# Projections of a decoder trunk in 32-bit floats: three products of high and low parts, or one plain product

## The chip, the core and the metric

The kernel runs on one core of one Trainium2 chip. The metric is the device time of one execution in microseconds (us). TensorE does the matrix products, ScalarE (ACT) and VectorE (DVE) the elementwise work, GpSimd (POOL) masks and a few loads, and SyncE (SP) issues nearly all loads of weights. Each engine runs its own instructions in program order and waits on semaphores for the others.

## The reference

A trunk of two layers over 256 tokens of width 1024, all in 32-bit floats. Layer 0 is a gated DeltaNet (chunked delta rule with a triangular solve for each head), layer 1 sparse attention with three branches over a shared K/V. Each layer ends in a SwiGLU of hidden width 2816 and a gated input embedding.

```python
for i in range(N_A):
    mix = gated_deltanet(rms_norm(h, mix_pre_norm[i]), gdn_w_in[i], ..., gdn_w_out[i])
    h = h + rms_norm(mix, mix_post_norm[i])
    h = channel_and_ple(h, i)
k_cmp, v_cmp, k_slc, v_slc, k_win, v_win = nsa_shared_kv(h, kv_norm, kv_w, cmp_pos, cmp_w1, cmp_w2)
for i in range(N_A, DEPTH):
    mix = nsa_attention(rms_norm(h, mix_pre_norm[i]), nsa_w_qg[j], nsa_w_o[j], k_cmp, ...)
    h = h + rms_norm(mix, mix_post_norm[i])
    h = channel_and_ple(h, i)

def channel_and_ple(h, i):
    f = swiglu(rms_norm(h, ffn_pre_norm[i]), ffn_w_in[i], ffn_w_out[i])
    h = h + rms_norm(f, ffn_post_norm[i])
    return h + (p[i] @ ple_w_in[i]) * jax.nn.sigmoid(h @ ple_w_gate[i])
```

Every `@` with a weight matrix is a "projection" here. With 256 tokens each weight is used little, and about 130 MB of weights pass through once.

## The kernel before

The weights are cut into units of at most 128x2048 floats (1 MB), and the units stand in one list of stages: `qkv` (16 units), `z` (8), `gout` (8), `fin0` (22), `fout0` (12), `pin0` (2), `gate0` (4), `kv` (6), `q` (4), `wo` (4), `fin1` (22), `fout1` (12), `pin1` (2), `gate1` (4). SyncE loads unit after unit. In `qkv` the loads go into a ring of six places, from then on into two places of `w_raw`.

Each unit is split before it is used. ACT copies `w_raw` to `w_hi`, which has a reduced 32-bit type (`fp32r`) that keeps fewer bits (L1098; by quarters L1235 in the delta stage and L1522 in attention). DVE then writes `w_lo` = `w_raw` - `w_hi` (L1561, L1731, L2127). The activations are split in the same way, ACT to `x_hi` and DVE to `x_lo` (L1594), one item waiting for the other engine's. A projection's product is then three matmuls of these reduced parts, hi*hi, hi*lo and lo*hi, added in PSUM.

Projections have two shapes. In `stage_unit` (`qkv`, part of `kv`, `q`) a 128x128 piece of the weights is stationary and 256 tokens stream past (L474 to L476). In `token_products` (all other stages) a 128-token piece of the activations is stationary and 512 columns of the weights stream past (L490 to L492). What is not a projection uses plain 32-bit matmuls before and after the change: transposes (L469), the sums of squares of the heads (L608), the delta rule's decay matrices (L678) and its solve (L705, L723), and the scores and outputs of attention (L984, L1024).

The order of work around the change is written out by hand. In the delta stage (four groups of four heads, `delta(j)`), TensorE puts a quarter of a `z` unit (`z_part`) into each level of the solve, and ACT and DVE split that quarter just ahead of it. In a SwiGLU block, TensorE takes two units and four transposes, ACT does silu and the copies, DVE the products with the gate. `unit_done` tells when TensorE has used a unit up, `lo_done` when it is split.

Of the kernel before, what the change touches and what calls it, by code (L numbers as in the profile page):

```python
# [5 lines left out]
P = 128  # L6
T = 256
# [20 lines left out]
F32R = mybir.dt.float32r  # L28
# [17 lines left out]
RING = 6  # L46
RING_OFF = 160


FLIPPED = ("gate0", "kv", "q", "wo", "fin1", "fout1", "pin1")  # L50


def place(stage, q):

    if stage.startswith("pin"):
        return 1 if stage in FLIPPED else 0
    return 1 - q if stage in FLIPPED else q
# [11 lines left out]
def build(nc, x, p, mix_pre_norm, mix_post_norm, ffn_pre_norm, ffn_post_norm, gdn_w_in, gdn_conv_w, gdn_a_log,  # L69
          gdn_dt_bias, gdn_o_norm, gdn_w_out, kv_norm, kv_w, cmp_pos, cmp_w1, cmp_w2, nsa_w_qg, nsa_w_o,  # L70
          ffn_w_in, ffn_w_out, ple_w_in, ple_w_gate, out):
    with ExitStack() as ctx:
# [19 lines left out]
        with nc.sbuf_tensor("o_split", [P, 32, T], F32R) as osplit:  # L92
            pass
        qkvT = sb("qkvT", [P, 32, T])
        rpre = sb("rstd_pre", [P, T])
        phl = sb("p_hi_lo", [P, 4, T], F32R)
# [19 lines left out]
        wtok = sb("w_small_split", [P, 2, KD, 5 * 16], F32R)  # L116
# [23 lines left out]
        with nc.sbuf_tensor("big", [P, 2 * KF, T], F32R) as big:  # L140
            pass
        gdn = sb("gdn", [P, 12800])

# [19 lines left out]
        wba = ar(KD, 2 * HV)  # L163
        wgt = ar(KD, 3 * NH)
# [66 lines left out]
        landed = [sem("landed0"), sem("landed1")]  # L231
        ring = landed + [sem(f"ring{i}") for i in range(2, RING)]
        S = {}
        for name in ("wt_act wt_dve hi_done lo_done hi_first lo_first unit_done x_in x_in1 w_first vec0_in vec_in small_in gain_in "
                     "cst_pool cst_dve mixg_ps mixg_sb xn_act xn_dve xt_ps h_ready "
                     "h_sq sq_ready root_done rpost_done xhi_done xlo_done vec_ps vec_sb pre_root rcol_done rb_ps rpre_done "
# [3 lines left out]
                     "y_ps y_sb t_ps t_sb ap_sb wp_sb zq_hi zq_lo hi_half wq_hi mk_dve p0_act mx0_dve z_ps w_upd u_ps vn_sb fv_sb s_ps s_sb ks_ps r1_sb o_ps o_sb o_sq on_dve on_root on_rec ot_sb "  # L240
                     "ot_ps ohi_done olo_done zs_sb "
                     "sg_done hid_done fhi_done flo_done pt_ps phi_done plo_done sgm_done "
# [27 lines left out]
        def o_low(head):  # L270

            j, n = divmod(head, 4)
            return 2 * j + n if n < 2 else HK + 2 * j + n - 2
# [6 lines left out]
        def ring_count(u):  # L280
            return 32 * (u // RING) + (16 if u % RING == 0 else 32)

# [1909 lines left out]
```

## Time and profile before

| | |
|---|---|
| runs shown | 969.92 us median of 3 (969.77 to 970.2) |
| profiled execution, its own time | 970.94 us |
| its span, first to last instruction | 968.9 us |
| instructions in the profile | 14299 |
| TensorE busy | 925.4 us (96%) |
| DVE busy | 583.3 us (60%) |
| ACT busy | 519.7 us (54%) |
| HBM read | 136.45 MB |

In the rows of the profile PE is TensorE's matmul, PEld its load of a stationary operand (which lies under the matmul before), and a letter q behind an engine's name means its queue. L490 is line 490 of the kernel before. The span and its own time differ by 2.0 us that lie around the instructions. Since matmuls are pipelined, a record's duration is not what it costs in a stream: the cost is the distance from one start to the next.

### The profile page before, as it was taken

Reading aid. Unit: us, or ns where it says so; the run is one execution under the profiler, and the core shown is the slowest. Engines: PE = TensorE matmul, PEld = TensorE weight load, DVE = VectorE, ACT = ScalarE, POOL = GpSimd, SP = SyncE. Lnnn points to the kernel's source line nnn. Section 1 sums busy time; section 2 is a strip of 40 time slices with the busy share of each in tenths; the row PEclk is TensorE's granted clock in tenths of the full one; section 3 lists DMA queues with packets and bytes.
Section 4 is the critical chain, followed back from the end, with each engine's and each line's share of the span. In section 5 each row is a group of like instructions: output and inputs, shape, how many; then the busy total and the mean of one; then the engine's idle time right before and its main releaser. Section 6 shows DMA issues by size and latency. Waiting matters only on the chain.

```text
span 968.9 us, 14299 instructions
## 1 busy us (share of the span) xinstructions
PE 925.4 (96%) x5437; PEld 781.1 (81%) x5437; DVE 583.3 (60%) x965; ACT 519.7 (54%) x919; POOL 23.3 (2%) x47
## 2 busy tenths in 40 slices
PE   5999989999999999999999999998889999999998
PEld 5989978797887877888887788997567788888776
DVE  5767775666566575555544666656857555554465
ACT  6554555766766446444443548245865644444352
POOL 5000000000000000000000000000000000000000
PEclk9999999999999999999999999999999999999999
DMA  9941202021112556777655654420024566565552
GB/s 320 330 138 44 88 0 88 10 78 44 45 45 90 193 166 212 236 232 240 192 175 171 208 186 154 150 88 2 1 89 141 169 191 193 174 191 176 171 187 100
DMA packets 105755, 138.30 MB, mean 143 GB/s; under 512 B 4569, under 2 KB 76514, under 8 KB 105698
## 3 DMA queue, kind: packets, MB, share of 16 engines
q1 hardware_dynamic: 103200, 130.04, 42.0%
q0 software_dynamic: 2160, 7.36, 2.1%
q8 instruction: 38, 0.62, 0.3%
q14 instruction: 19, 0.16, 0.1%
q10 hardware_dynamic: 338, 0.12, 0.0%
HBM read 136.45 MB, written 1.05 MB: 142 GB/s over the span
## 4 chain that ended last, share of the span: by engine, by line
PE 79%; ACT 10%; DVE 8%; issue 2%; ACTq 0%; DMA 0%; SPq 0%; DVEq 0%
PE ps L490 16%; PE ps L492 16%; PE ps L491 16%; PE ps L469 4%; PE ps L474 4%; PE ps L476 4%; PE ps L475 4%; DVE w_lo L1561 3%; ACT w_hi L1098 3%; PE ps L705 3%; PE ps L723 3%; PE ps L938 1%; PE ps L984 1%; ACT qkvT L1495 1%; PE ps L608 1%
## 5 line engine op out<-in xcount | busy, mean ns | idle before, releaser
L1561 DVE TENSOR_TENSOR w_lo<-w_raw,w_hi 128x2048 fp32r<-128x2048 f32 (+2 forms) x100 | 220.7, 2207 | 203.4 <-ACT w_hi L1098 203.3
L1098 ACT ACTIVATE w_hi<-w_raw 128x2048 fp32r<-128x2048 f32 (+2 forms) x100 | 184.4, 1844 | 191.0 <-PE ps L492 150.0
L490 PE MATMUL ps<-w_hi,x_hi 128*128 128x512 f32 x480 | 193.0, 402 | 7.4 <-DVE gdn L1772 2.2
L492 PE MATMUL ps<-w_hi,x_lo 128*128 128x512 f32 x480 | 187.7, 391 | 0.0
L491 PE MATMUL ps<-w_lo,x_hi 128*128 128x512 f32 x480 | 187.2, 390 | 0.0
L490 PEld LDWEIGHTS ps<-w_hi,x_hi 128*128 128x128 f32 x480 | 90.2, 188 | 29.7 <-issue 7.4
L492 PEld LDWEIGHTS ps<-w_hi,x_lo 128*128 128x128 f32 x480 | 90.1, 188 | 19.4
L491 PEld LDWEIGHTS ps<-w_lo,x_hi 128*128 128x128 f32 x480 | 90.3, 188 | 16.8
L474 PE MATMUL ps<-x_hi,w_hi 128*128 128x256 f32 x320 | 92.2, 288 | 0.3 <-DVE w_lo L1607 0.3
L475 PE MATMUL ps<-x_lo,w_hi 128*128 128x256 f32 x320 | 90.9, 284 | 0.0
L490 PE MATMUL ps<-w_hi,big 128*128 128x512 f32 x224 | 89.9, 401 | 1.0 <-DVE w_lo L1561 1.0
L476 PE MATMUL ps<-x_hi,w_lo 128*128 128x256 f32 x320 | 90.8, 284 | 0.0
L491 PE MATMUL ps<-w_lo,big 128*128 128x512 f32 x224 | 88.8, 396 | 0.0
L492 PE MATMUL ps<-w_hi,big 128*128 128x512 f32 x224 | 88.7, 396 | 0.0
L474 PEld LDWEIGHTS ps<-x_hi,w_hi 128*128 128x128 f32 x320 | 61.7, 193 | 3.5 <-issue 3.4
L475 PEld LDWEIGHTS ps<-x_lo,w_hi 128*128 128x128 f32 x320 | 61.7, 193 | 0.0
L476 PEld LDWEIGHTS ps<-x_hi,w_lo 128*128 128x128 f32 x320 | 61.7, 193 | 0.0
L1377 ACT ACTIVATE scr<-ps,rstd_col 128x256 f32<-128x256 f32 x44 | 20.6, 474 | 60.7 <-PE ps L492 60.7
L490 PEld LDWEIGHTS ps<-w_hi,big 128*128 128x128 f32 x224 | 42.2, 188 | 13.3 <-DVE w_lo L1561 3.2
L492 PEld LDWEIGHTS ps<-w_hi,big 128*128 128x128 f32 x224 | 42.2, 188 | 10.3
L491 PEld LDWEIGHTS ps<-w_lo,big 128*128 128x128 f32 x224 | 42.2, 188 | 9.7
L469 PE MATMUL ps<-ident,scr 128*128 128x128 f32 x200 | 35.2, 284 | 5.3 <-ACT scr L1181 5.3
(309 smaller groups left out, 1492.0 us busy)
## 6 DMA issues: line engine op xcount, KB each, us to landing
w_raw<-in_ffn_w_in SPq DMA_DIRECT2D x88, 512.0 KB, 4.5
w_raw<-in_ffn_w_out SPq DMA_DIRECT2D x40, 512.0 KB, 4.1
w_raw<-in_gdn_w_in SPq DMA_DIRECT2D x28, 512.0 KB, 4.8
gdn<-in_gdn_w_in SPq DMA_DIRECT2D x20, 512.0 KB, 8.8
w_raw<-in_gdn_w_out SPq DMA_DIRECT2D x16, 512.0 KB, 4.5
w_raw<-in_ple_w_gate SPq DMA_DIRECT2D x16, 512.0 KB, 4.5
w_raw<-in_kv_w SPq DMA_DIRECT2D x12, 512.0 KB, 4.4
qkvT<-in_cmp_w POOLq DMA_DIRECT2D x8, 512.0 KB, 5.3
```

Source lines behind the costliest of these rows:

```text
L469: return nc.tensor.transpose(o, i, ident[:, :])
L474: mm(o, whi[:, q, col:col + P], xh(k), start=start, stop=False, skip_group_check=True)
L475: mm(o, whi[:, q, col:col + P], xl(k), start=False, stop=False, skip_group_check=True)
L476: return mm(o, wlo[:, q, col:col + P], xh(k), start=False, stop=stop, skip_group_check=True)
L490: mm(o, hi, w_h, start=first and kk == 0, stop=False, skip_group_check=True)
L491: mm(o, hi, w_l, start=False, stop=False, skip_group_check=True)
L492: return mm(o, lo, w_h, start=False, stop=end and kk == n - 1, skip_group_check=True)
L705: last = mm(bank((4, 0)[c], 2, P)[:, n, :], a_, r, start=True, stop=True)
L723: last = mm(bank(2 + c, 2, P)[:, n, :], TTp[:, c, n, :] if v else even0[:, :], yb[:, c, n, :], start=True, stop=True)
L1098: A(whi[:, place(stage, q), c0:c0 + n], ring_raw(u) if stage == "qkv" else raw[:, q, 0:n], ACT.Copy).then_inc(S["hi_done"], 1)
L1377: A(sil[:, par, a, :], bank(2 * par + a, 2, T)[:, 0, :], ACT.Silu, scale=rcol[:, a:a + 1]).then_inc(S["sg_done"], 1)
L1561: V.tensor_tensor(wlo[:, s, c0:c0 + n], ring_raw(u) if stage == "qkv" else raw[:, q, 0:n], whi[:, s, c0:c0 + n], ALU.subtract).then_inc(S[ ...
```

## The change

Each projection is one plain matmul of 32-bit operands. `w_hi`, `w_lo`, `x_lo` and all instructions that make them are gone, and the activations are written once, in turn by ACT (even items) and DVE (odd items), without one waiting for the other. Weights go to a ring of seven places and from there straight to TensorE; SyncE waits only until TensorE has used up the unit seven back. The device loops of the SwiGLU blocks are written out. GpSimd's eight loads for the compression weights are spread over twice as many units.

```diff
-        raw = sb("w_raw", [P, 2, 8 * UW])
-        whi = sb("w_hi", [P, 2, 8 * UW], F32R)
-        wlo = sb("w_lo", [P, 2, 8 * UW], F32R)
-        xhi = sb("x_hi", [P, KD, T], F32R)
-        xlo = sb("x_lo", [P, KD, T], F32R)
+        raw = sb("w_raw", [P, RING, 8 * UW])
+        xs = sb("x_normed", [P, KD, T])
...
+        def arrived(engine, u):
+
+            engine.wait_ge(ring[u % RING], 32 * (u // RING) + (16 if u % RING == 0 else 32))
...
+                    if u >= RING:
+                        sp.wait_ge(S["unit_done"], u - RING + 1)
+                    load(stage, m)
...
-                o, col = bank(b, 2, T)[:, tile, :], k * UW + tile * P
-                mm(o, whi[:, q, col:col + P], xh(k), start=start, stop=False, skip_group_check=True)
-                mm(o, whi[:, q, col:col + P], xl(k), start=False, stop=False, skip_group_check=True)
-                return mm(o, wlo[:, q, col:col + P], xh(k), start=False, stop=stop, skip_group_check=True)
+                col = k * UW + tile * P
+                return mm(bank(b, 2, T)[:, tile, :], place(u)[:, col:col + P], x_(k), start=start, stop=stop,
+                          skip_group_check=True)
...
-                o, w_h, w_l = bank(b, NW), whi[:, q, kk * NW:(kk + 1) * NW], wlo[:, q, kk * NW:(kk + 1) * NW]
-                mm(o, hi, w_h, start=first and kk == 0, stop=False, skip_group_check=True)
-                mm(o, hi, w_l, start=False, stop=False, skip_group_check=True)
-                return mm(o, lo, w_h, start=False, stop=end and kk == n - 1, skip_group_check=True)
+                return mm(bank(b, NW), x_(k0 + kk, a), place(u)[:, kk * NW:(kk + 1) * NW], start=first and kk == 0,
+                          stop=end and kk == n - 1, skip_group_check=True)
...
-                if n >= 2:
-                    act.wait_ge(S["xlo_done"], n - 1)
+                if n % 2:
+                    return
...
-                A(whi[:, place(stage, q), c0:c0 + n], ring_raw(u) if stage == "qkv" else raw[:, q, 0:n],
-                  ACT.Copy).then_inc(S["hi_done"], 1)
...
-                V.tensor_tensor(wlo[:, s, c0:c0 + n], ring_raw(u) if stage == "qkv" else raw[:, q, 0:n], whi[:, s, c0:c0 + n],
-                                ALU.subtract).then_inc(S["lo_done"], 1)
```

On TensorE, in the first head group of the delta stage, one level of the solve with its quarter of a `z` unit (2 products) stands before the change as

```order
L469 MATMUL ps<-ident,scr 128x128 x2
L490 MATMUL ps<-w_hi,x_hi 128x512
L491 MATMUL ps<-w_lo,x_hi 128x512
L492 MATMUL ps<-w_hi,x_lo 128x512
L490 MATMUL ps<-w_hi,x_hi 128x512
L491 MATMUL ps<-w_lo,x_hi 128x512
L492 MATMUL ps<-w_hi,x_lo 128x512
L723 MATMUL ps<-gdn 128x128 x2
```

and after it as

```order
L665 MATMUL ps<-gdn,even_rows 128x128 x2
L422 MATMUL ps<-ident,scr 128x128 x2
L441 MATMUL ps<-w_raw,x_normed 128x512 x2
L665 MATMUL ps<-gdn 128x128 x2
L647 MATMUL ps<-gdn,scr 128x128 x2
```

The place and the neighbours of a product stay as they were; three matmuls have become one.

On DVE, at the start of the first SwiGLU (from the last item of the activations into the blocks of the device loop), the rows before the change are

```order
L1594 SCALAR_TENSOR_TENSOR x_lo<-ps,vectors,x_hi 128x128 x10
L1561 TENSOR_TENSOR w_lo<-w_raw,w_hi 128x2048
L1586 RECIPROCAL rstd_col<-rstd_col 128x2
L1926 SCALAR_TENSOR_TENSOR scr<-ps,rstd_col,scr 128x256 x2
L1561 TENSOR_TENSOR w_lo<-w_raw,w_hi 128x2048
```

and after it

```order
L1412 TENSOR_SCALAR x_normed<-ps,vectors 128x128 x6
L1403 RECIPROCAL rstd_col<-rstd_col 128x2
L1686 SCALAR_TENSOR_TENSOR scr<-ps,rstd_col,scr 128x256 x22
L1640 TENSOR_TENSOR scr<-ps,post_gains 128x512 x2
L1652 TENSOR_SCALAR root_bias<-sum_squares 128x2
```

The writes of `w_lo` have gone from between the gate products, and half of the activations' items are no longer DVE's.

## Rows read from the trace of the kernel before

**Rows 1.** Page, busy time of each engine (us, share of the span, instructions).
```profile
PE 925.4 (96%) x5437; PEld 781.1 (81%) x5437; DVE 583.3 (60%) x965; ACT 519.7 (54%) x919; POOL 23.3 (2%) x47
```

**Rows 2.** Page, 40 slices of 24.2 us: GB/s of the DMA.
```profile
GB/s 320 330 138 44 88 0 88 10 78 44 45 45 90 193 166 212 236 232 240 192 175 171 208 186 154 150 88 2 1 89 141 169 191 193 174 191 176 171 187 100
```

**Rows 3.** Page, the chain that ended last, by engine.
```profile
PE 79%; ACT 10%; DVE 8%; issue 2%; ACTq 0%; DMA 0%; SPq 0%; DVEq 0%
```

**Rows 4.** Waits of TensorE: who waited for whom, us in total, times, longest.
```profile
PE ps L469 <- ACT scr L1181: 5.3, 1, 5.3
PE ps L585 <- POOL cmp_mask L426: 4.7, 1, 4.7
PE ps L984 <- ACT qkvT L1495: 3.2, 5, 1.1
PE ps L1024 <- ACT qkvT L1509: 2.8, 4, 0.7
PE ps L490 <- DVE w_lo L1561: 2.3, 9, 0.4
PE ps L490 <- DVE x_lo L1594: 2.0, 2, 1.0
PE ps L490 <- issue: 1.7, 1, 1.7
PE ps L474 <- DVE w_lo L1561: 1.7, 2, 1.4
```

**Rows 5.** Costliest group of DVE by line: count, busy us, mean ns, idle before.
```profile
L1561 DVE TENSOR_TENSOR w_lo<-w_raw,w_hi 128x2048 fp32r<-128x2048 f32 (+2 forms) x100 | 220.7, 2207 | 203.4 <-ACT w_hi L1098 203.3
```

**Rows 6.** Timeline of TensorE in a SwiGLU block: start us, us, then the instruction.
```profile
399.83 0.39 PE L490 MATMUL ps<-w_hi,x_hi 128*128 128x512 f32 x1
...
404.60 0.39 PE L490 MATMUL ps<-w_hi,x_hi 128*128 128x512 f32 x1
```

**Rows 7.** Timeline of TensorE in the attention's output projection.
```profile
716.58 0.39 PE L490 MATMUL ps<-w_hi,big 128*128 128x512 f32 x1
...
718.69 0.40 PE L490 MATMUL ps<-w_hi,big 128*128 128x512 f32 x1
```

**Rows 8.** Timeline of TensorE in the query projection.
```profile
650.00 0.28 PE L474 MATMUL ps<-x_hi,w_hi 128*128 128x256 f32 x1
...
651.44 0.28 PE L474 MATMUL ps<-x_hi,w_hi 128*128 128x256 f32 x1
```

**Rows 9.** Timeline of TensorE, plain products: one of 512 columns, then two of 256.
```profile
264.80 1.02 PE L678 MATMUL ps<-gdn,tri_gt 128*128 128x512 f32 x2
...
265.66 0.38 PE L669 MATMUL ps<-qkvT 128*128 128x128 f32 x2
...
32.80 1.04 PE L608 MATMUL ps<-scr,column_selector 128*16 128x256 f32 x4
```

**Rows 10.** Groups of TensorE by line and form: count, busy us, mean ns.
```profile
L490 PE MATMUL ps<-w_hi,x_hi 128*128 128x512 f32 x480 | 193.0, 402 | 7.4 <-DVE gdn L1772 2.2 <-DVE x_lo L1594 2.0 <-DVE x_lo L1592 1.6
L490 PE MATMUL ps<-w_hi,big 128*128 128x512 f32 x224 | 89.9, 401 | 1.0 <-DVE w_lo L1561 1.0
L490 PE MATMUL ps<-w_hi,o_split 128*128 128x512 f32 x64 | 25.1, 392 | 1.7 <-issue 1.7
L891 PE MATMUL ps<-w_hi,p_hi_lo 128*128 128x512 f32 x16 | 6.4, 402 | 0.0
L474 PE MATMUL ps<-x_hi,w_hi 128*128 128x256 f32 x320 | 92.2, 288 | 0.3 <-DVE w_lo L1607 0.3
L474 PE MATMUL ps<-big,w_hi 128*128 128x256 f32 x64 | 18.3, 285 | 1.7 <-DVE w_lo L1561 1.7
L678 PE MATMUL ps<-gdn,tri_gt 128*128 128x512 f32 x16 | 8.2, 592 | 0.0
```

**Rows 11.** Timeline of ACT in one attention pair.
```profile
694.91 0.63 ACT L1522 ACTIVATE w_hi<-w_raw 128x512 fp32r<-128x512 f32 x1
696.24 0.87 ACT L1509 ACTIVATE qkvT<-ps 128x384 f32<-128x384 f32 x2 [0.70 <-PE ps L469]
```

More of the change, by code:

```diff
@@ L27 @@
 F32 = mybir.dt.float32
-F32R = mybir.dt.float32r
 BF16 = mybir.dt.bfloat16
@@ L45 @@
 QKV_BANKS = (1, 2, 3, 7)
[L46 to L57, printed above, removed]
+RING = 7
 def unit_width(stage, u):
@@ L380, in _ @@
-            stream("z")
-            stream("gout")
-            ffn_weights(0)
-            for u in range(6):
-                sp.wait_ge(S["lo_done"], U0["kv"] + u - 1)
-                load_kv(u)
-            for i in range(PAIRS["q"]):
-                for q in range(2):
-                    sp.wait_ge(S["lo_done"], U0["q"] + 2 * i + q - 1)
-                    load("q", i, q)
-            stream("wo")
-            ffn_weights(1)
+            sp.dma_start(first[:, 4:8, :], source("qkv", 0, 0)[:, 4:8, :]).then_inc(ring[0], 16)
@@ L392, in _ @@
+            for stage, n_pairs in STAGES:
+                for m in range(2 * n_pairs):
+                    u = U0[stage] + m
+                    if u == 0:
+                        continue
+                    if u >= RING:
+                        sp.wait_ge(S["unit_done"], u - RING + 1)
+                    load(stage, m)
             for c in range(2):
@@ L506, in unit_by_token @@
                             ready(k0 + kk, a)
-                        last = token_products(q, n, banks[a], xs, a, kk, k0, first, end)
+                        last = token_products(u, n, banks[a], x_, a, kk, k0, first, end)
                     if a == 0:
@@ L1158, in post @@
                         squares_of_y(n, name, banks, 0, 0)
-                    split(name, u % 2, u // 2)
                     if u == per + 1:
@@ L1316, in delta @@
                     decay_a(j + 1, 1)
-                else:
-                    for part in range(4):
-                        quarter(U0["gout"], part)
                 o_out(1, j)
@@ L1401, in ffn_and_ple @@
                 block_(0, 0, False)
-                with act.Fori(0, 5) as i:
-                    block_(i * 2 + 1, 1, True)
-                    block_(i * 2 + 2, 0, True)
+                for i in range(1, 11):
+                    block_(i, i % 2, True)
                 def extra(u):
@@ L1821, in delta @@
                 V.tensor_copy(vn[:, 1], bank(2, 4, P)).then_inc(S["vn_sb"], 1)
-                if j < 3:
-                    z_quarter(8 * j + 8)
-                else:
-                    for part in range(4):
-                        quarter(U0["gout"], part)
             def o_root(j):
@@ L1881, in post @@
                         res_out(n, banks, 0, 0)
-                    split(name, u % 2, u // 2)
                     if u == per + 1:
```

547 lines of the change are left out of this document (154 added, 393 removed).

## Prediction

> **What bounds the kernel now.** I read the busy times first: TensorE is busy 925.4 of 968.9 us [rows 1], so it stands still for 43.5 us in all, and nothing that another engine does faster can give back more than that. The chain that ended last looks different, with 10% on ACT and 8% on DVE [rows 3]. That is no reserve of 18%: the chain is followed back from waiter to releaser, and while it runs through ACT or DVE, TensorE has other products to do. The list of TensorE's own waits says what it really stood for [rows 4]. The largest two, 5.3 and 4.7 us, are the opening of the kernel (the first normalization, the first mask). Waits for a split weight are 2.3 and 1.7 us, and the 1.7 us called issue stands in front of the first `gout` product, which needs its split unit too. DVE spends 220.7 us on 100 writes of `w_lo` alone, but sat idle 203.4 us in front of them waiting for ACT [rows 5]; it is not near its limit. So the question is what TensorE pays for a product in the one form and in the other.
>
> **What a product costs now.** The distance between starts counts. In a SwiGLU block the first matmul of one product starts at 399.83 us and that of the seventh product after it at 404.60 [rows 6]: 4.77 / 7 = 0.681 us for three matmuls. In the attention's output projection three products take 718.69 - 716.58 = 2.11 us, 0.703 each [rows 7]. Both rates occur over the run, and I take the middle, 0.692. With 256 columns, four products take 651.44 - 650.00 = 1.44 us [rows 8], 0.360 each.
>
> **What a plain product costs.** The kernel already has some. The matmul with `tri_gt` is called 8 times in the program (4 groups of 2 chunks) and has 16 records [rows 10], so a plain product is two records. Two of them start at 264.80 us and the engine's next matmul starts at 265.66 [rows 9]: 0.86 us for 512 columns, with its load of stationary data hidden. For 256 columns the nearest row is four records of L608, from first start to last end 1.04 us [rows 9]. If they start half of 0.43 apart, the last of them lasts 1.04 - 3 x 0.215 = 0.39, which is what a matmul of 512 columns lasts in [rows 6]: a plain record of 256 columns is as long as twice its columns, and the distances fit. So two records of 256 columns cost 0.43. L608 holds only 16 stationary columns against 128 in a projection, but the record with 512 columns holds 128 and agrees, so I take 0.432.
>
> For 512 columns the row gives 0.857 (two records that share 0.86, rounded in the view). Whether the slower rate of [rows 7] also touches plain records no row shows. If each of the two loses the same 0.007 us that one of the three loses now ((0.703 - 0.681) / 3), the product is 0.872. I take 0.862, near the bare row, since most of the run goes at the rate of [rows 6].
>
> A rule of the Trainium skill bears on this: the page FP8 and Floating Point Precision, section TensorE Precision Notes, says that true 32-bit products take four passes through the array, for the high and low parts of both operands. The trace agrees in the sum if a pass is 512 columns at 2.4 GHz, an estimate of 4 x 0.213 = 0.853 us. What else the rule could mean is the second rival below.
>
> **The sum.** There are 480 + 224 + 64 + 16 = 784 products with 512 columns and 320 + 64 = 384 with 256 [rows 10].
> - 784 x (0.862 - 0.692) = +133.3 us. Bounds: 784 x (0.857 - 0.692) = 129.4 from below, and 784 x (0.872 - 0.681) = 149.7 from above.
> - 384 x (0.432 - 0.360) = +27.6 us, between 26.5 (0.429) and 30.7 (0.440).
> - 16 small products for the logits, priced as a 256-column one: +1.2 us.
> - All splitting and subtracting on ACT and DVE vanishes. On its own account it is worth nothing, because TensorE's products cover it. What it gives back are waits: 2.3 + 1.7 for split weights, 1.7 in front of `gout`, and 1.0 of the 2.0 for `x_lo` (its two hops through ACT and DVE become one) [rows 4], 6.7 us in all. The opening 10.0 us stays. The waits of attention, 3.2 + 2.8 us, mostly stay: ACT's splitting of a quarter (0.63 us from 694.91) is followed by 0.70 us in which ACT waits for TensorE's transposes anyway [rows 11], so it leaves a longer wait; I count 1. Of the 19.8 us in smaller waits that [rows 4] doesn't list (43.5 less the 23.7 of these rows), many are for DVE or ACT in the delta stage, and I count 5. Together -13, with bounds of -4 (only the split weights) and -28 (all but the opening and half of the rest of attention).
> - Nothing is added to a queue ahead of a late one. SyncE's new wait looks seven units back, where the old one looked two back. A 1 MB unit with 8 products of 512 columns will last 8 x 0.862 = 6.9 us, that is 152 GB/s, and the DMA has carried 320 and 330 GB/s in the first slices [rows 2]. The written-out loops cost TensorE nothing that a row would show.
>
> So the span is 968.9 + 133.3 + 27.6 + 1.2 - 13 = 1118.0 us. Its own time was 970.9 where the span was 968.9, hence 1120, and the profiled execution stood 1.0 above the median: 1119 us. The bounds give 968.9 + 129.4 + 26.5 + 1.2 - 28 + 1 = 1099 and 968.9 + 149.7 + 30.7 + 1.2 - 4 + 1 = 1148. I count both ends as unlikely together and give the case a range of its own of 1103 to 1137.
>
> **Rivals.**
> - *Weights come late.* The loads hang on `unit_done`, and a ring that drains would stop TensorE. It speaks for it that 22 slices ask for 140 to 240 GB/s [rows 2]; against it, that TensorE asks for less than before in each stage and the ring is deeper. If in the two SwiGLU stages (88 units) each unit came 0.5 us late, it would be 1119 + 44 = 1163 us. Chance 3%.
> - *A pass costs what a matmul costs today.* Today three matmuls are three passes at 0.692 / 3 = 0.231. If four passes cost four times this, a product costs 0.923 and one of 256 columns 0.480: 784 x 0.231 + 384 x 0.120 = +227 us instead of +161, so 1119 + 66 = 1185 us. This is how the four passes of the Trainium skill's page would read if the small loss in every matmul came once for each pass. Against it stands the pair in [rows 9] at 0.86. It would need the projections to differ from L678, for instance because their stationary data change with each product. Chance 5%.
> - *Faster than before.* The plain product is cheaper in a long stream than in the short bursts of [rows 9], because its two records overlap where the same columns pass twice. With the waits that are given back, the time falls below the present one once the two kinds together cost less than +13 us more, that is below 0.711 for a product of 512 columns with the other at its ratio of a half. If the second record were wholly hidden (0.43 and 0.215), the projections would fall by 784 x 0.262 + 384 x 0.145 = 261 us, to some 705 us. Against it: in [rows 9] the two records of L678 already stand back to back. Chance 3%.
> - *No change within 0.2%*, about what a measurement of this kernel can tell from none, needs a price within 2 us of that point by chance. 1%.
>
> **How the numbers follow.** The main case has 88%, and it is the predicted time. Its own range takes in some 80 of these. The rest lies mostly above. The range given is 1103 to 1138. Faster 3%, same 1%, slower 96%.
>
> **What would show it.** TensorE's records of a projection should be two for a product, with 0.43 us from start to start at 512 columns and 0.215 at 256; its busy time near 1088 us, and its idle time near 30, of which 10 are the opening. DVE should fall below 300 us (220.7 us of L1561 go, and the other subtractions) and ACT too. The 16 products of a SwiGLU block, 16 x 0.681 = 10.9 us now, should last 13.8. The prediction is wrong if the distance is 0.46 (second rival), if TensorE waits for `w_raw` by name of a DMA (first), or if the distance is 0.35 or less (third). If the distances are right and the time isn't, the waits were judged wrong.

## The result, and the profile after

The changed kernel takes 1112.46 us (median of 4 runs, 1111.7 to 1113.14), the kernel before 970.06 us on the same chip (4 runs, 969.77 to 972.05). The ratio is 1.1463, with a 95% interval of 1.1443 to 1.1483: 14.6% slower. The profiled execution took 1112.04 us and has a span of 1110.1 us, 141.2 us more than the 968.9 us before.

These lines of the page of the changed kernel answer to [rows 1], [rows 2], [rows 3] and [rows 10]: busy times, GB/s of the DMA in 40 slices of 27.8 us, the chain that ended last, and the groups of products by line and form.

```profile
PE 1079.6 (97%) x4253; PEld 641.4 (58%) x4253; DVE 271.7 (24%) x727; ACT 281.1 (25%) x721; POOL 23.2 (2%) x47
...
GB/s 313 259 115 115 151 40 75 38 39 39 39 76 128 152 156 170 171 170 161 160 152 163 213 136 151 76 114 39 2 112 122 147 150 152 151 133 140 116 104 38
...
PE 94%; ACT 4%; DVE 1%; issue 1%; ACTq 0%; DVEq 0%
...
L441 PE MATMUL ps<-w_raw,x_normed 128*128 128x512 f32 x960 | 422.2, 593 | 3.4 <-DVE gdn L1562 2.2
...
L441 PE MATMUL ps<-w_raw,gdn 128*128 128x512 f32 x448 | 194.0, 592 | 0.0
...
L427 PE MATMUL ps<-x_normed,w_raw 128*128 128x256 f32 x640 | 141.6, 381 | 0.0
```

L441 is the product with 512 columns and L427 the one with 256. Where [rows 10] had 480 records of each of three lines with `x_hi` or `x_lo`, there are 960: two for a product. TensorE was busy 96% and is now busy 97%, in a longer span. DVE has fallen from 583.3 to 271.7 us and ACT from 519.7 to 281.1, and the chain that ran through them for 18% of the span [rows 3] runs through them for 5%. None of that shortened anything that TensorE had to do.

What TensorE waited for, from the list of its waits, which answers to [rows 4]:

```profile
PE ps L422 <- ACT scr L1080: 5.3, 1, 5.3
PE ps L527 <- POOL cmp_mask L379: 4.7, 1, 4.7
PE ps L914 <- ACT qkvT L1343: 3.2, 5, 1.1
PE ps L954 <- ACT qkvT L1357: 2.8, 4, 0.7
PE ps L441 <- DVE gdn L1562: 2.2, 4, 0.5
...
PE ps L441 <- ACT x_normed L1039: 1.3, 2, 0.6
```

The opening (5.3 and 4.7) and attention (3.2 and 2.8) stand as they were. The waits for `w_lo` and the 1.7 us called issue have gone, the 2.0 for `x_lo` has become 1.3 for `x_normed`, and no wait of TensorE names a DMA.

The price of a product is read from the timeline of TensorE. The first column is the start of the first record of a row, the second the time to the end of its last.

```profile
20.74 13.98 PE L427 MATMUL ps<-x_normed,w_raw 128*128 128x256 f32 x64
...
344.60 6.60 PE L441 MATMUL ps<-w_raw,qkvT 128*128 128x512 f32 x15
...
443.82 6.60 PE L441 MATMUL ps<-w_raw,x_normed 128*128 128x512 f32 x15
...
569.65 6.60 PE L441 MATMUL ps<-w_raw,gdn 128*128 128x512 f32 x15
```

A single record of 512 columns lasts 0.59 us, so from one start to the next it is (6.60 - 0.59) / 14 = 0.429 us, and a product of two records costs 0.858. In `qkv` it is (13.98 - 0.38) / 63 = 0.216, or 0.432 for a product. The three rows of 512 columns lie in `gout`, `fin0` and `fout0` and read alike.

The windows of the two stages of the first SwiGLU in the changed kernel, `fin0` and `fout0` (cut 0.4 us ahead of their first products), give the length, the busy time of PE, PEld, DVE, ACT and POOL, TensorE's granted clock, the DMA's share and GB/s:

```profile
386.70:543.10 156.40, 156.05 (x400) 71.61 (x401) 14.24 (x34) 21.88 (x46) 3.77 (x5) 1.00 0.51 161
543.10:619.50 76.40, 76.40 (x186) 34.21 (x185) 4.05 (x8) 5.51 (x12) 2.78 (x4) 1.00 0.51 172
```

TensorE is busy from end to end at a granted clock of 1.00, the level of 2.4 GHz, with 161 and 172 GB/s beside it. By stages, from the start of a stage's first product to that of the next stage's (the last one to the end of the span), and with what the products alone would add (their count times the difference of the two prices, that of before read stage by stage):

| stage | before, us | after, us | difference | products alone |
|---|---|---|---|---|
| to the first product | 14.2 | 13.6 | -0.6 | |
| `qkv`, 256 products of 256 columns | 121.5 | 136.6 | +15.1 | +19.6 with the logits |
| `z` and the delta rule, 64 of 512 | 172.9 | 179.3 | +6.5 | +10.6 |
| `gout`, 64 | 46.6 | 57.5 | +10.9 | +11.3 |
| `fin0` and `fin1`, 176 each | 127.5 | 156.4 | +28.9 each | +30.8 each |
| `fout0` and `fout1`, 88 each | 63.6 | 76.4 | +12.8 each | +13.7 each |
| `pin`, `gate`, both | 66.3 | 77.7 | +11.4 | +14.0 |
| `kv`, 64 of 256 and 16 of 512 | 54.8 | 60.6 | +5.8 | +7.1 |
| `q` and attention, 64 of 256 | 83.1 | 87.9 | +4.8 | +4.6 |
| `wo`, 32 | 27.3 | 31.2 | +3.9 | +5.0 |

The last column adds up to +161.2 us, the one before it to +141.2. So 20 us were given back, nearly a quarter of it in `qkv`, a fifth in the delta stage, and the rest a little everywhere.

### The profile page after: what moved, and what is told of

It reads as the page before. It is cut to its first block, busy times and chain, and to the rows that moved or that the text cites. A ratio compares the mean times of both kernels' runs of the same rounds, so it can differ in the third digit from the quotient of the medians.

```text
span 1110.1 us, 10744 instructions
## 1 busy us (share of the span) xinstructions
PE 1079.6 (97%) x4253; PEld 641.4 (58%) x4253; DVE 271.7 (24%) x727; ACT 281.1 (25%) x721; POOL 23.2 (2%) x47
## 3 DMA queue, kind: packets, MB, share of 16 engines
HBM read 136.45 MB, written 1.05 MB: 124 GB/s over the span
## 4 chain that ended last, share of the span: by engine, by line
PE 94%; ACT 4%; DVE 1%; issue 1%; ACTq 0%; DVEq 0%
PE ps L441 59%; PE ps L427 15%; PE ps L422 4%; PE ps L647 3%; PE ps L665 2%; PE ps L868 1%; PE ps L823 1%; PE ps L914 1%; ACT qkvT L1343 1%; PE ps L550 1%; PE ps L514 1%; ACT qkvT L1348 1%; PE ps L597 0%; PE ps L620 0%; PE ps L718 0%
## 5 line engine op out<-in xcount | busy, mean ns | idle before, releaser
L441 PE MATMUL ps<-w_raw,x_normed 128*128 128x512 f32 x960 | 422.2, 593 | 3.4 <-DVE gdn L1562 2.2
L441 PEld LDWEIGHTS ps<-w_raw,x_normed 128*128 128x128 f32 x960 | 177.8, 190 | 206.0 <-issue 204.1
L441 PE MATMUL ps<-w_raw,gdn 128*128 128x512 f32 x448 | 194.0, 592 | 0.0
L441 PEld LDWEIGHTS ps<-w_raw,gdn 128*128 128x128 f32 x448 | 84.6, 190 | 104.2 <-issue 103.4
L427 PE MATMUL ps<-x_normed,w_raw 128*128 128x256 f32 x640 | 141.6, 381 | 0.0
L427 PEld LDWEIGHTS ps<-x_normed,w_raw 128*128 128x128 f32 x640 | 120.5, 190 | 19.4 <-issue 3.6
L1438 DVE SCALAR_TENSOR_TENSOR gdn<-ps,conv_cols,gdn 128x255 f32<-128x255 f32 (+2 forms) x96 | 38.8, 473 | 72.9 <-ACT gdn L1095 72.9
L441 PE MATMUL ps<-w_raw,qkvT 128*128 128x512 f32 x128 | 55.3, 592 | 0.0
L441 PEld LDWEIGHTS ps<-w_raw,qkvT 128*128 128x128 f32 x128 | 24.2, 190 | 29.6 <-issue 29.6
L665 PEld LDWEIGHTS ps<-gdn 128*128 128x128 f32 x192 | 27.3, 191 | 16.8 <-issue 16.8
L647 PE MATMUL ps<-gdn,scr 128*128 128x128 f32 x192 | 31.7, 287 | 1.8 <-ACT scr L1139 1.8
L665 PE MATMUL ps<-gdn 128*128 128x128 f32 x192 | 30.7, 282 | 0.2
```

The lines of the kernel that those rows point to most:

```text
L427: return mm(bank(b, 2, T)[:, tile, :], place(u)[:, col:col + P], x_(k), start=start, stop=stop, skip_group_check=True)
L441: return mm(bank(b, NW), x_(k0 + kk, a), place(u)[:, kk * NW:(kk + 1) * NW], start=first and kk == 0, stop=end and kk == n - 1, skip_group ...
L647: last = mm(bank((4, 0)[c], 2, P)[:, n, :], a_, r, start=True, stop=True)
L665: last = mm(bank(2 + c, 2, P)[:, n, :], TTp[:, c, n, :] if v else even0[:, :], yb[:, c, n, :], start=True, stop=True)
L1438: stt(out=late, in0=bank(QKV_BANKS[s], 2, T)[:, n, 0:T - 3 + j], scalar=cw[:, j, 2 * u + n:2 * u + n + 1], in1=late, op0=ALU.mult, op1=ALU ...
```

## The experiments

Three questions were open: where the 20 us came back from, whether the loads or the depth of the ring matter, and why three reduced matmuls cost 0.681 us in one stage and 0.703 in another [rows 6, 7]. The last is what decides how much the form before could still give.

**The old frame with one plain product.** Everything of the kernel before stays: the splitting, its waits, two places of `w_raw`, the device loops. Only the type of the parts is plain, and one matmul is left of three.

```diff
-F32R = mybir.dt.float32r
+F32R = mybir.dt.float32
...
-                mm(o, hi, w_h, start=first and kk == 0, stop=False, skip_group_check=True)
-                mm(o, hi, w_l, start=False, stop=False, skip_group_check=True)
-                return mm(o, lo, w_h, start=False, stop=end and kk == n - 1, skip_group_check=True)
+                return mm(o, hi, w_h, start=first and kk == 0, stop=end and kk == n - 1, skip_group_check=True)
```

> The kernel before with nothing changed but the product: each projection is one plain product of the copies in w_hi and x_hi (now full 32-bit copies), while all copies and subtractions, their waits, the six and two places for weights and the device loops stay. My theory: TensorE's price of the product is the whole of the rise, 784 x 0.169 + 384 x 0.073 + 1.2 = about 162 us, and the 20 us given back in the changed kernel come from the removed splitting; then this run is near 970 + 162 - 0 to 5 = 1127 to 1132 us. Rival one: what came back did so because TensorE takes longer and everybody else is in time; then this run is near 1112 us, like the changed kernel. Rival two: part of the rise comes from the ring, the written-out loops or the shared items; then this run is below 1110 us.

Measured: 1118.63 us (1118.14 to 1119.1), 1.1517 of before (1.1497 to 1.1536), span 1117.0. From the page and the waits of this kernel:

```profile
PE 1082.7 (97%) x4253; PEld 642.1 (57%) x4253; DVE 583.9 (52%) x965; ACT 519.4 (46%) x919; POOL 23.1 (2%) x47
...
PE ps L488 <- DVE x_lo L1586: 2.0, 2, 1.0
...
PE ps L488 <- issue: 1.7, 1, 1.7
...
PE ps L474 <- DVE w_lo L1599: 0.3, 1, 0.3
```

DVE still works 583.9 us and ACT 519.4, yet the kernel is only some 6 us slower than the changed one. The products alone would have added 161.2 us, and the spans say 1117.0 - 968.9 = 148.1. So 13 of the 20 us come back although all the splitting is still done: with a unit lasting longer on TensorE, the same splitting is mostly in time (TensorE's idle time is 1117.0 - 1082.7 = 34.3 us, where it was 43.5 before and is 30.5 in the changed kernel). Of the named waits of [rows 4], the 4.0 us for `w_lo` L1561 are gone and those for `x_lo` and the 1.7 of issue are still there. I had expected most of the 20 us to hang on the work itself, and the rival was nearer.

**The new frame with three reduced matmuls.** The changed kernel with a ring of six and without any splitting, but with three matmuls of the reduced type for each product, on a fixed tile of ones in place of the weights.

```diff
-                return mm(bank(b, NW), x_(k0 + kk, a), place(u)[:, kk * NW:(kk + 1) * NW], start=first and kk == 0,
-                          stop=end and kk == n - 1, skip_group_check=True)
+                for i in range(PARTS):
+                    last = mm(bank(b, NW), x_(k0 + kk, a), reduced(u)[:, kk * NW:(kk + 1) * NW],
+                              start=first and kk == 0 and i == 0, stop=end and kk == n - 1 and i == PARTS - 1,
+                              skip_group_check=True)
+                return last
```

> The changed kernel's frame (ring of six places, no splitting, same waits and loads), but each product is three matmuls of reduced type whose weights are a fixed tile of ones, so the projections' values aren't the reference's. My theory: the time is that of the kernel before less what the removed splitting gives back, 950 to 957 us, and three matmuls still cost 0.68 us. Rival: the distance of 0.227 us instead of 0.215 of the reduced matmuls is made by the splits on ACT and DVE beside them; then it falls to 0.215 and the time to some 925 us.

Measured: 952.8 us (952.16 to 953.29), 0.981 of before (0.9794 to 0.9826). In the timeline of this kernel, one row of `fin0` and one of `fout0`:

```profile
389.82 6.51 PE L454 MATMUL ps<-w_fixed,x_normed 128*128 128x512 f32 x28
...
489.81 6.48 PE L454 MATMUL ps<-w_fixed,big 128*128 128x512 f32 x27
```

(6.51 - 0.39) / 27 = 0.2267 us and (6.48 - 0.39) / 26 = 0.2342 us for a matmul: the two rates of before, with no splitting on ACT and DVE beside them. So the slower rate is not these engines' doing. It fits what the Trainium skill says in SBUF — State Buffer, section Who interferes with whom, that TensorE never waits on another engine's access. The frame by itself is worth 971.12 - 952.8 = 18.3 us. Put beside the 13 us of the run before, this says that most of the stalls can be taken away by either means, by a slower TensorE or by the absence of the splits; the two don't add up.

**The new frame with one reduced matmul.** The same kernel with one matmul for each product.

```diff
-PARTS = 3
+PARTS = 1
```

> As the run before, with a single reduced matmul for each product (same fixed tile). If TensorE binds alone, it falls by two thirds of the products: 952 - 784 x 0.46 - 384 x 0.24 = about 500 us. If the loads bind next, 138 MB at the 320 GB/s of the first slice hold it at 430 us, below that. If the delta stage and attention have chains of their own (their lengths now are 179 and 88 us), these stay near 160 and 83 us and the time is 520 to 580 us.

Measured once: 608.71 us, span 606.6, at a mean granted clock of 0.963, where the kernels above have 0.999 or more. That misses the expectation from above, and some of the excess may be the clock's. From its page and its waits:

```profile
GB/s 305 323 357 349 386 22 70 71 0 70 70 29 112 1 69 96 294 351 347 348 348 372 379 385 377 348 357 149 141 7 2 2 192 301 348 349 364 387 387 236
...
PE ps L454 <- DMA w_raw<-in_ffn_w_in: 16.9, 20, 2.4
PE ps L454 <- DMA w_raw<-in_ffn_w_out: 15.1, 16, 4.1
```

Here, with a single matmul for each product, the loads become a bound of the SwiGLU stages: most slices there read 347 to 387 GB/s, and TensorE waits for weights by name of a DMA. The changed kernel asks for 161 and 172 GB/s in these stages. An estimate from these rows: a unit of 8 products at 350 GB/s takes 1.05 MB / 350 GB/s = 3.0 us, 0.375 us for a product, so weights would come late where a product costs less than that, less than half of what it costs now.

**A ring of four.** The changed kernel with RING = 4 in place of 7.

```diff
-RING = 7
+RING = 4
```

> The changed kernel with a ring of four places in place of seven, nothing else. My theory: loads are far from binding at 124 GB/s over the span, so nothing moves outside the first units: 1112 to 1114 us. Rival: the depth of seven is what kept TensorE from waiting for weights; then there are waits for w_raw by name of a DMA and the time is 1118 us or more.

Measured: 1112.34 us (1112.03 to 1112.39), 1.1443 of before (1.1426 to 1.1461). The depth is worth nothing here.

**The delta stage's splitting put back.** The changed kernel (ring of six), with a copy of 128x512 on ACT and a subtraction of 128x512 on DVE on an idle tile wherever the kernel before split a quarter of `z`. Nobody waits for them.

```diff
+            def quarter_work(n=1):
+                for _ in range(n):
+                    if qv[0]:
+                        dve.wait_ge(S["quarter_dve"], qv[0])
+                    V.tensor_tensor(spare[:, 1536:2048], spare[:, 0:512], spare[:, 512:1024],
+                                    ALU.subtract).then_inc(S["quarter_dve"], 1)
+                    qv[0] += 1
...
                     update(v - 1, 1)
+                    quarter_work()
```

> The changed kernel (ring of six) with the work of the split quarters put back into the delta stage alone: ACT copies and DVE subtracts 128x512 of an idle tile at each place where the kernel before had a quarter of z or gout, and nobody waits for them. The delta stage lasted 172.9 us before, 179.3 in the changed kernel and 183.2 in the kernel before with plain products. My theory: the 3.9 us between the last two are ACT's and DVE's time in the chain of the solve, so the stage takes 182.5 to 183.5 us and the kernel 1115 to 1117 us. Rival: they are TensorE's waits for the quarters themselves; then the stage stays at 179.3 and the kernel at 1112.

Measured: 1113.82 us (1113.29 to 1114.36), 1.1458 of before (1.144 to 1.1475), span 1112.2. The delta stage takes 180.4 us, against 179.3 in the changed kernel and 183.2 in the old frame with a plain product. Of the 3.9 us between the last two the work on ACT and DVE explains 1.1; my theory had given it nearly all. Another 1.7 is the wait called issue in front of `gout`'s first product, which is there in the old frame and not here, and falls into the stage's length as I measure it. Some 1.1 us stay unexplained. (A further 0.9 us came in `qkv`, where an idle tile is first filled.)

**Tiles at other places.** In the kernel before, `big` and `gdn`, which share their bytes, move from the end of SBUF to right behind `w_lo`, and `x_hi` and `x_lo` go to the end. `fin` and `gate` take their stationary operand from `x_hi` and `x_lo`, `fout` and `wo` from `big`. No instruction changes.

```diff
         wlo = sb("w_lo", [P, 2, 8 * UW], F32R)
-        xhi = sb("x_hi", [P, KD, T], F32R)
-        xlo = sb("x_lo", [P, KD, T], F32R)
+        with nc.sbuf_tensor("big", [P, 2 * KF, T], F32R) as big:
+            pass
+        gdn = sb("gdn", [P, 12800])
...
         ost = sb("o_stats", [P, 3, TT, 4])
+        xhi = sb("x_hi", [P, KD, T], F32R)
+        xlo = sb("x_lo", [P, KD, T], F32R)
```

> The kernel before with the tile big (and gdn over it) placed right behind w_lo in SBUF and x_hi, x_lo at the end, nothing else changed. In the kernel before a reduced matmul starts 0.2277 us after the last where x_hi is stationary in the SwiGLU input, and 0.2343 where big is, in the stages fout, kv and wo. Theory: the place in SBUF makes it; then the two rates change sides: the 1056 matmuls of the two fin stages get 0.0066 us slower (+7), the 528 + 48 + 96 of fout, kv and wo get faster (-4.4), and the total is about +2 us. Rival: it is how big is used (its high and low parts 22 blocks apart, its 512-column weights); then each rate stays and the total is unchanged.

Measured: 975.66 us (974.67 to 975.81), 1.0043 of before (1.0026 to 1.006). In the timeline of this kernel, the first matmul of products in `fin0`, then in `fout0`:

```profile
400.50 0.39 PE L490 MATMUL ps<-w_hi,x_hi 128*128 128x512 f32 x1
...
404.72 0.39 PE L490 MATMUL ps<-w_hi,x_hi 128*128 128x512 f32 x1
...
501.09 0.39 PE L490 MATMUL ps<-w_hi,big 128*128 128x512 f32 x1
...
505.18 0.39 PE L490 MATMUL ps<-w_hi,big 128*128 128x512 f32 x1
```

Six products each: 4.22 / 6 = 0.703 us in `fin0`, 4.09 / 6 = 0.682 in `fout0`. The rates have changed places with the tiles, while the instructions are the same. So where the tiles lie makes the difference between [rows 6] and [rows 7].

**All operands at the low end.** In the kernel before, `big`, `gdn`, `o_split` and `qkvT` stand right behind `x_lo`, so that the operands of a product lie below 166 KB of the partition (by the kernel's allocation), all but `p_hi_lo` of `pin0` and `pin1`, which comes to lie at 200 KB.

```diff
         xlo = sb("x_lo", [P, KD, T], F32R)
+        with nc.sbuf_tensor("big", [P, 2 * KF, T], F32R) as big:
+            pass
+        gdn = sb("gdn", [P, 12800])
+        with nc.sbuf_tensor("o_split", [P, 32, T], F32R) as osplit:
+            pass
+        qkvT = sb("qkvT", [P, 32, T])
```

> The kernel before with its three reduced products, and the tiles that hold stationary activations moved down in SBUF: x_hi and x_lo, then big and gdn, then o_split and qkvT, all in front of h, post_gains and scr. Theory from the run with big moved (stationary tiles up to about 147 KB: 0.2273 us, from 178 KB on: 0.2343): all of fin, fout, gate, kv, wo go at 0.2273, so fout, wo and kv lose 0.007 us on each of 528 + 96 + 48 matmuls, 4.7 us, and some in z; the time is 0.4 to 0.6% below the kernel before, 965 to 966 us. Rival: the rate hangs on the distance between the tile and w_hi rather than on its place; then some other stage gets slower and the sum stays. gout (o_split now ends at 166 KB) tells whether the border lies below that.

Measured: 967.61 us (966.45 to 968.92, 5 runs) against 972.37, ratio 0.9953 (0.994 to 0.9967). This kernel is 0.5% faster than the one before, within what was expected, with all three products. In its `fout0`, and then in its `pin0`:

```profile
499.66 0.39 PE L490 MATMUL ps<-w_hi,big 128*128 128x512 f32 x1
...
505.10 0.39 PE L490 MATMUL ps<-w_hi,big 128*128 128x512 f32 x1
...
546.44 0.39 PE L891 MATMUL ps<-w_hi,p_hi_lo 128*128 128x512 f32 x1
...
548.48 0.39 PE L891 MATMUL ps<-w_hi,p_hi_lo 128*128 128x512 f32 x1
```

5.44 / 8 = 0.680 us, and 2.04 / 3 = 0.680 in `pin0` too, although `p_hi_lo` lies as far out as `big` did before. Each `fout` is 1.5 us shorter than before (62.05 against 63.6), `wo` 0.45.

**Weights at the far end.** The same kernel with `w_hi` and `w_lo` as the last tiles, from 196 KB.

```diff
-        whi = sb("w_hi", [P, 2, 8 * UW], F32R)
-        wlo = sb("w_lo", [P, 2, 8 * UW], F32R)
...
         ost = sb("o_stats", [P, 3, TT, 4])
+        whi = sb("w_hi", [P, 2, 8 * UW], F32R)
+        wlo = sb("w_lo", [P, 2, 8 * UW], F32R)
```

> The kernel of e7 with w_hi and w_lo moved to the far end of SBUF (from 196 KB), so that the tiles of activations lie low and the weights high. If what counts is the place of the stationary operand, then the 512-column products keep their 0.2273 us (activations stationary) and the 256-column ones of qkv, kv and q (weights stationary), now 0.120, get slower: 1152 matmuls by up to 0.007 are +8 us, 976 us. If any operand far away counts, the 512-column ones go to 0.2343 as well: 2352 x 0.007 = +16 us more, 992 us. If only the moving one counts, 512 columns get slower and 256 don't: 984 us.

Measured: 976.21 us (975.79 to 977.05), 1.0051 of before (1.0034 to 1.0068). In its `fin0`, eight products:

```profile
399.64 0.39 PE L490 MATMUL ps<-w_hi,x_hi 128*128 128x512 f32 x1
...
405.24 0.39 PE L490 MATMUL ps<-w_hi,x_hi 128*128 128x512 f32 x1
```

5.60 / 8 = 0.700 us. So the moving operand's place counts too, not the stationary one's alone, and every stage of 512 columns has the slower rate. With 256 columns, where the weights are stationary, it went the other way: four products in `qkv` take 61.40 - 59.99 = 1.41 us, 0.353 each, against 0.360 in [rows 8]. Neither single operand's place explains both runs.

**Activations and weights at the far end.** Last, `x_hi` and `x_lo` go behind `w_lo` as well.

```diff
         wlo = sb("w_lo", [P, 2, 8 * UW], F32R)
+        xhi = sb("x_hi", [P, KD, T], F32R)
+        xlo = sb("x_lo", [P, KD, T], F32R)
```

> The kernel of the last run but with x_hi and x_lo behind w_lo as well, so that in qkv, z, fin0, fin1 and the gates both operands of a product lie in the last 48 KB; big and o_split stay in the middle. Nothing is left out. Theory, each far operand costs by itself: a matmul of 512 columns in fin rises from the 0.233 us (weights far alone) and 0.234 (activations far alone) to about 0.240, since the two excesses over 0.2273 add up (0.006 + 0.007); fin then lasts about 133 us against 127.5, and the whole kernel some 982 to 985 us. Rival, the excess is one and the same, whichever operand has it: 0.234, fin 131, the kernel 976 to 978. Second rival, what counts is that the two operands lie far from each other: with both at the end fin is back at 0.227 and 127.5 us, and the kernel near 971, with fout (weights far, big in the middle) as in the last run at 63.4.

Measured: 972.43 us (970.56 to 973.74, 10 runs) against 971.93, ratio 1.0009 (1.0 to 1.0019). In its timeline, two rows of `gout`, two of `fin0` and two of `fout0`:

```profile
322.29 0.40 PE L490 MATMUL ps<-w_hi,o_split 128*128 128x512 f32 x1
...
329.99 0.40 PE L490 MATMUL ps<-w_hi,o_split 128*128 128x512 f32 x1
...
401.69 0.39 PE L490 MATMUL ps<-w_hi,x_hi 128*128 128x512 f32 x1
...
405.09 0.39 PE L490 MATMUL ps<-w_hi,x_hi 128*128 128x512 f32 x1
...
500.12 0.39 PE L490 MATMUL ps<-w_hi,big 128*128 128x512 f32 x1
...
505.02 0.39 PE L490 MATMUL ps<-w_hi,big 128*128 128x512 f32 x1
```

`fin0`, both operands far: 3.40 / 5 = 0.680, the faster rate again. `fout0`, weights far and `big` low: 4.90 / 7 = 0.700. `gout`, weights far and `o_split` low: 7.70 / 11 = 0.700. With 256 columns, where both are far now, `qkv` is back at 0.360. So the theory that each far operand costs by itself fell, and the second rival came out in `fin0`. But it isn't the distance in bytes either: in `gout` here, `w_hi` starts some 96 KB behind the start of `o_split` and 63 KB behind its end, and the rate is the slower one, while in the kernel before `o_split` starts some 82 KB behind the start of `w_hi` and ends some 115 KB behind it, at the faster rate. Nor is it a side of some line in the partition, with both operands below it or both above. `p_hi_lo` in the run with all operands low lies at 200 KB with its weights below 66 KB, at 0.680. With `big` moved, the high parts of `o_split` lie from 166 to 182 KB, across any such line, and `gout` has the faster rate all the same:

```profile
324.98 0.39 PE L490 MATMUL ps<-w_hi,o_split 128*128 128x512 f32 x1
...
330.42 0.39 PE L490 MATMUL ps<-w_hi,o_split 128*128 128x512 f32 x1
```

5.44 / 8 = 0.680. What fits every stage is a detail of the starting byte, which the kernels' allocation gives:

| kernel | tiles that start 32 bytes past a multiple of 64 | products of 512 columns at the slower rate |
|---|---|---|
| before | `big` (177888) | `fout`, `wo`, `kv` |
| three reduced matmuls, new frame | `big` (173280) | `fout`, `wo`, `kv` |
| `big` moved | `x_hi` (212704) | `fin`, `gate`, `z` |
| all low | none of the operands | none |
| weights far | `w_hi` (196320) | all |
| both far | `w_hi` (179936), `x_hi` (212704) | `fout`, `wo`, `kv`, `gout`, `pin` |

Every other operand starts at a multiple of 64 bytes (`x_lo` and `w_lo` always like their high parts). A product of 512 columns has the faster rate where its two operands have the same remainder, and the slower one where they differ. The far tiles had the odd remainder because tiles of a few bytes stand in front of them. No run moved a tile by 32 bytes alone, so this is read from the placements and not shown by an experiment of its own, and why it costs anything stays open.

**Two reduced products of three.** In the kernel before, the product of `x_hi` and `w_lo` is left out of each projection; the splitting stays.

```diff
                 mm(o, hi, w_h, start=first and kk == 0, stop=False, skip_group_check=True)
-                mm(o, hi, w_l, start=False, stop=False, skip_group_check=True)
                 return mm(o, lo, w_h, start=False, stop=end and kk == n - 1, skip_group_check=True)
```

> The kernel before without the product of x_hi and w_lo: the low part of the weights is left out (it is still computed by DVE), so the result has less precision. TensorE's part falls by 784 x 0.227 + 384 x 0.120 = 224 us. If TensorE still binds everywhere: 970 - 224 = 746 us. If the splitting comes next (a unit of a SwiGLU takes TensorE 8 x 0.454 = 3.6 us, ACT 1.9 and DVE 2.3 us in sequence, over two places), it ends 5 to 10% above that, at 780 to 820 us.

Measured once: 892.09 us, span 890.1, 80 us below before and above both expectations, at a granted clock of 0.973. Its longest waits on TensorE, and the chain that ended last:

```profile
PE 30%; ACT 23%; DMA 20%; DVE 20%; issue 4%; SPq 2%; ACTq 0%; DVEq 0%
...
PE ps L489 <- DVE w_lo L1558: 75.6, 57, 3.5
PE ps L474 <- DVE w_lo L1558: 11.0, 6, 3.2
```

With TensorE a third cheaper, the splits are late 63 times, 86.6 us in all, where they were late for 4.0 us before [rows 4]. The chain goes from load to ACT to DVE to TensorE and round again. I put this down to the two places of `w_raw`, which leave no room to run ahead; no run of this frame had more places.

**The same with a short subtraction.** All operands low as above, two products, and DVE's subtraction of the weights cut to one column (one of its four places in the code is shown).

```diff
-                V.tensor_tensor(wlo[:, s, c0:c0 + n], ring_raw(u) if stage == "qkv" else raw[:, q, 0:n], whi[:, s, c0:c0 + n],
-                                ALU.subtract).then_inc(S["lo_done"], 1)
+                V.tensor_tensor(wlo[:, s, c0:c0 + 1], ring_raw(u)[:, 0:1] if stage == "qkv" else raw[:, q, 0:1],
+                                whi[:, s, c0:c0 + 1], ALU.subtract).then_inc(S["lo_done"], 1)
```

> The kernel of e7 without the product of x_hi and w_lo, and with DVE's subtraction of the weights cut to one column (it keeps the order of the waits), so the low part of the weights is left out. In e8 TensorE waited 87 us for w_lo by name, and the waits for DVE's x_lo and h were longer too. Theory: DVE's 2.2 us for each unit behind ACT's 1.9 made these; without them the time is 967.6 - 224 = 745 us plus some 20 for what ACT's copy and the two places for loads still hold up, 750 to 780. Rival: it was the two places and the loads behind them (e8's chain has 20% on DMA); then it stays above 820.

Measured: 799.75 us (797.15 to 801.0), 0.8227 of before (0.8206 to 0.8247). That lies between the theory (750 to 780) and the rival (above 820). DVE's subtraction was most of the waits, and not all of the excess:

```profile
PE ps L489 <- DVE w_lo L1558: 14.5, 15, 2.8
...
PE ps L474 <- DVE w_lo L1558: 5.5, 3, 3.2
```

These are 20.0 us in place of 86.6, at a granted clock of 0.978.

**And with one product.** The product of `x_lo` and `w_hi` left out as well.

```diff
                 mm(o, hi, w_h, start=first and kk == 0, stop=False, skip_group_check=True)
-                return mm(o, lo, w_h, start=False, stop=end and kk == n - 1, skip_group_check=True)
```

> As the run before with the product of x_lo and w_hi left out too: one reduced product for each projection, of real weights, so both low parts are left out. In the frame without splitting this took 608.7 us. With ACT's 1.9 us for each unit and two places for the loads, I expect 650 to 720 us, with TensorE waiting for splits or loads in the SwiGLU stages. If the two places don't hold it up, it is at 610 to 630.

Measured once: 767.65 us, outside the expectation, at a mean granted clock of only 0.908. The chains of the two kernels, first with two products, then with one, and of the second its longest wait on TensorE:

```profile
PE 38%; ACT 24%; DMA 23%; DVE 6%; issue 6%; SPq 2%; ACTq 1%; DVEq 0%
```

```profile
ACT 32%; PE 26%; DMA 24%; DVE 8%; issue 7%; SPq 2%; ACTq 1%
...
PE ps L488 <- DVE w_lo L1555: 100.7, 62, 5.3
```

From three products to two the old frame gains 80 us, with the subtraction out of the way and the tiles placed well 172, and from there to one only 32 more. In the new frame, three reduced matmuls to one were worth 952.8 - 608.7 = 344 us. With one product TensorE still waits 100.7 us in `token_products` for `w_lo`, though its subtraction is a single column; so what is late must stand in front of it, in ACT's copy or the load. So the old frame, with ACT's copy and two places, is held up near 770 us by something other than the products. How much of this is the copy, the two places or the lower clock was not told apart. It lies far below both kernels, and none of it shows in [rows 1 to 4].

## Why the prediction was right, and where it was not

**The price of a plain product** decided everything, and was right: 0.862 predicted for 512 columns and 0.858 measured, 0.432 for 256 columns and 0.432 measured. The pair at 264.80 us in [rows 9] was a good guide although its neighbours are other instructions; the bare 0.857 would have been better still. That a plain record pays the slower rate of [rows 7] too, which I had left open up to 0.872, is wrong: the rows of `fin0` and `fout0` above both read 6.60 us for 15 records, and the activations of the second start 32 bytes past a multiple of 64 (`gdn` at 173280), the others' at a multiple. The rule of four passes in the Trainium skill (FP8 and Floating Point Precision, TensorE Precision Notes) agrees: 0.858 is four times 0.2146. The second rival, by which each pass would cost what a reduced matmul costs, falls: 0.227 to 0.234 us is what those pay, and four times that would be 0.91 to 0.94.

**What a product cost before.** I took 0.692, the middle of two rates. Weighted by how many products run at each, from the starts of all of them, it is 0.689: the faster rate has more of them. That makes the term 784 x (0.858 - 0.689) = +132.5 us, and I had +133.3. The 256-column term is +27.6 as predicted.

**The waits.** "Together -13" was the term that was mis-sized; 20 us came back. Its items against the lists: `w_lo` 4.0 gone as said, issue 1.7 gone as said, `x_lo` 2.0 to 1.3 where I counted 1.0, attention not changed at all where I counted 1. The small ones that neither of the lists above shows fell from 19.8 us to 13.2 (TensorE's idle 30.5 less 17.3 in the rows that answer to those of [rows 4]), 6.6 where I counted 5. These make 13.0, and the page says the same: idle time went from 43.5 to 30.5 us. The other 7 us were never idle time. The step that failed is a sentence of the first part, that TensorE "stands still for 43.5 us in all, and nothing that another engine does faster can give back more than that". A record of 512 columns lasts 0.39 us and its successor can start after 0.23, so 0.16 us of a stall lie inside a busy record and in no list. The trace of the kernel before has such stalls; one in the first SwiGLU:

```profile
358.78 0.40 PE L492 MATMUL ps<-w_hi,x_lo 128*128 128x512 f32 x1
359.32 0.50 PE L490 MATMUL ps<-w_hi,x_hi 128*128 128x512 f32 x1
359.66 0.39 PE L491 MATMUL ps<-w_lo,x_hi 128*128 128x512 f32 x1
```

The two starts come 0.54 and 0.34 us after the one before, where 0.227 is usual: 0.43 us are lost, and only 0.14 of it (from 359.18 to 359.32) is idle time. Nine of TensorE's waits stand like this inside a stream of 512 columns. From the starts they cost some 4.4 us, and 2.0 of it is idle time. In the changed kernel no wait stands inside such a stream. These nine make 2.4 of the 7 us; the rest I infer from the sum.

**The reason for the give-back** was half wrong. I wrote that the splitting vanishes and gives its waits back. The old frame with a plain product, which keeps it, gets 13 of the 20 us back all the same. Only some 7 us need the new frame, and the runs don't tell apart which of its changes (no splitting, the ring, the written-out loops, the shared items) gives them; the splitting's work in the delta stage is worth 1.1 of them.

**The other rivals.** Weights late: no wait of TensorE for a DMA in the changed kernel, a ring of four is as good as one of seven, and the loads bind the new frame only in the run with one reduced matmul. (The 88 units in this rival's price were a slip: 22 and 12 units, twice, are 68, so it would have been 1153 us.) Faster by overlapping records: 0.858 against the 0.711 that it needed. The signs named beforehand are there: starts 0.43 and 0.216 us apart, DVE and ACT below 300 us, 16 SwiGLU products in 13.7 us (16 x 0.858) where I had 13.8, idle time 30.5 where I had 30. Only busy time, 1079.6 us, is below the 1088 I gave, by the 7 us that were hidden in it and a little in the products. The predicted 1119 us and the measured 1112.5 differ by the same amount.

## What to carry to other kernels

One plain 32-bit product costs 0.858 us for 512 columns where three reduced ones cost 0.68 to 0.70, so where TensorE is the bound, half of two other engines' work set free is worth only the waits that go with it. The kernel before usually holds a row with the price of the new form somewhere, even with other neighbours (here a decay matrix): take it bare. Waits that leave with a piece of work can as well leave because the engine that waited got slower, so a run with the work left in is needed before they are booked to it. And the idle time of a pipelined engine is no upper limit of what its waits cost: compare the distances between starts.

## What the hardware showed unexpectedly

The place of a tile in SBUF changes the rate of a matmul in the reduced type. In a long stream with 512 columns it is 0.227 us a matmul where both operands start with the same remainder by 64 bytes (both 0, or both 32), and 0.233 to 0.234 where one has 0 and the other 32. With 256 columns it is 0.118 instead of 0.120 where the stationary operand has 32 and the moving one 0. Where only two products stand between short matmuls, as in `z`, it is 0.231 on average even with equal remainders. Plain matmuls show nothing of it: 0.429 us in each stage. Moving tiles alone made the kernel before 0.5% faster (967.61 us), and moving them badly 0.4 to 0.5% slower. The remainder is read from six allocations and their traces, and was not tried alone.

Also, a reduced matmul of 512 columns costs 0.227 us at best in a stream, while each of the two passes of a plain record costs 0.2146. The Trainium skill gives 215.7 ns for a warm 512-column matmul in TensorE: Matmul & The Clock Gate, section Wait — 56ns, not 53.3ns?; the plain passes agree with it, the reduced matmuls pay some 11 ns more.
